# A hybrid decoder layer on eight cores: gated heads first, gate projection on four column tiles, banded keys projected once, silu from exp and ln

### What is the reference?

```python
proj = jnp.einsum('bsd,de->bse', x, w_in)          # d = 2048
q_g, k_g, v_g, g_g, gk_lo, q_s, k_s, v_s = jnp.split(proj, pts, axis=-1)
# 4 gated heads, dk = 128, dv = 256; gk_lo has rank 16
gk = log_sigmoid(gk_lo @ w_gk2 + b_gk) / 16
gla = chunked_gated_linear_attention(q_g, k_g, v_g, gk)   # state (128, 256) per head
gla = rmsnorm(gla) * norm_w * silu(g_g)
# banded attention: 16 query heads, 2 key heads of 64, window 128, a sink per head
swa = banded_attention(q_s, k_s, v_s, sinks)
mix = concat(gla, swa) @ w_out
x = layer_norm(2 ** 0.25 * x + mix)
h = square(relu(x @ w_up))                          # 2048 -> 8192
x = layer_norm(2 ** 0.25 * x + h @ w_down)
```

### What was edited?

- The 16 columns of the gate's first projection are padded to 32, and its 16 pieces of the 2048 inputs go to four groups of 32 output columns of TensorE's array, four pieces in each; the second gate product has the weights four times below each other, so that it adds the four partial sums. It then reads 128 rows where it read 16.
- The banded keys are projected once, with both heads in one product, and copied from PSUM into the two halves of `ksT`; before they were projected twice over, a head at a time. The banded values are projected feature by token and transposed; before they were projected token by feature. The weights of both, with the gate's, lie in one array, and the first short pass loads the gate's 512 columns alone.
- The output gate is made from exp, ln, exp on ScalarE and a product on VectorE in the place of ScalarE's silu.
- The order in a full pass: banded queries of the first group, the gated heads with the first banded group beside them, then the banded queries of the second group with the last gated head's chunks beside them; the second group's blocks run under those and under the first eight units of the output projection. The residual rows of the first four blocks are loaded ahead of the second group's queries.
- The recorder keeps track of pieces of 256 bytes in the two large activation buffers.

The diff, cut to its core (the arrays made on the host are laid out to suit):

```diff
-GRAIN = {"small": 4, "bnst": 96, "negcC": 32, "eC": 32}
+GRAIN = {"xreg0": 256, "xreg1": 256, "small": 4, "bnst": 96, "negcC": 32, "eC": 32}
...
-w_kv = din("w_kv", [2, 128, 4096])
+w_kv = din("w_kv", [128, 4608])
...
-w_gk2 = din("w_gk2", [16, 512])
+w_gk2 = din("w_gk2", [128, 512])
...
-gkloT = EY[0:16, 0:1024]
+gkloT = EY[:, 0:1024]
+vsT_h = [tmpr_t[:, i, 0:256].bitcast(BF16) for i in range(2)]
...
         for kc in range(16):
             mm(out_ap, xT[:, kc, t * 128:(t + 1) * 128], wv[:, kc, c0:c0 + n], kc == 0, kc == 15)
 
+    def ks_copies(bk, c0, n):
+        for g in range(2):
+            for d in range(2):
+                cp("dve" if g else "act", ksT[d * 64:(d + 1) * 64, g, c0:c0 + n], bk[g * 64:(g + 1) * 64, 0:n])
+
     def misc():
-        w1i, w1 = load_w(w_kv[0], 16, 256)
-        w0i, w0 = load_w(w_kv[1][:, 0:2304], 16, 144)
+        need = full or pi == 1
+        if need:
+            w1i, wall = load_w(w_kv, 1, 4608)
+            w1 = wall[:, 0, 0:4096].rearrange("p (k n) -> p k n", n=256)
+            wg1 = wall[:, 0, 4096:4608].rearrange("p (k n) -> p k n", n=32)
+        else:
+            w1i, wg1 = load_w(w_kv[:, 4096:4608], 16, 32)
         issue_x(8)
         for half in range(2):
+            hs = slice(half * 512, (half + 1) * 512)
             bk = next_bank()
-            proj_fm(w0, 128, 16, half, bk)
-            cp("act", gkloT[:, half * 512:(half + 1) * 512], bk[0:16, :])
-            yield
+            for j in range(4):
+                for i in range(4):
+                    mm(bk[32 * i:32 * (i + 1), :], wg1[:, 4 * i + j, :], xT[:, 4 * i + j, hs], j == 0, j == 3)
+            cp("act", gkloT[:, hs], bk[:, :])
+            if not full:
+                yield
             if full:
-                for g in range(2):
-                    bk = next_bank()
-                    proj_fm(w1, g * 128, 128, half, bk)
-                    cp("act", ksT[:, g, 128 + half * 512: 128 + (half + 1) * 512], bk[:, :])
-                    yield
+                bv = next_bank()
+                proj_fm(w1, 128, 128, half, bv)
+                cp("dve", vsT_h[half], bv[:, :])
+                yield
             elif pi == 1 and half == 1:
-                for g in range(2):
-                    bk = next_bank()
-                    for kc in range(16):
-                        mm(bk[:, 0:128], w1[:, kc, g * 128:(g + 1) * 128], xT[:, kc, 896:1024], kc == 0, kc == 15)
-                    cp("act", ksT[:, g, 1024:1152], bk[:, 0:128])
                 bk = next_bank()
-                proj_tm(w0, 0, 128, 7, bk[:, 0:128])
+                for kc in range(16):
+                    mm(bk[:, 0:128], w1[:, kc, 0:128], xT[:, kc, 896:1024], kc == 0, kc == 15)
+                ks_copies(bk, 1024, 128)
+                bk = next_bank()
+                proj_tm(w1, 128, 128, 7, bk[:, 0:128])
                 cp("act", vs[:, 8, :], bk[:, 0:128])
                 yield
             for h in range(4):
                 bk = next_bank()
-                mm(bk[:, :], wgk2_b[:, h * 128:(h + 1) * 128], gkloT[:, half * 512:(half + 1) * 512], True, True)
+                mm(bk[:, :], wgk2_b[:, h * 128:(h + 1) * 128], gkloT[:, hs], True, True)
                 tf = tmpf[(h * 2 + half) % 4]
                 act(tf, bk[:, :], AF.Exp, bias=negb[:, h:h + 1], scale=-1.0)
                 act(tf, tf, AF.Ln, bias=1.0)
-                P.add("dve", lambda hh, o=c_f[:, h, half * 512:(half + 1) * 512], d0=pat_f[:, :], d1=tf:
+                P.add("dve", lambda hh, o=c_f[:, h, hs], d0=pat_f[:, :], d1=tf:
                       hh.tensor_tensor_scan(o, d0, d1, 0.0, ALU.mult, ALU.add), [pat_f[:, :], tf],
-                      [c_f[:, h, half * 512:(half + 1) * 512]])
+                      [c_f[:, h, hs]])
             if full:
                 yield
                 bk = next_bank()
+                proj_fm(w1, 0, 128, half, bk)
+                ks_copies(bk, 128 + half * 512, 512)
+                yield
+                bkb = next_bank()[:, :].bitcast(BF16)
                 for j in range(4):
-                    proj_tm(w0, 0, 128, half * 4 + j, bk[:, j * 128:(j + 1) * 128])
-                cp("act", vs[:, 1 + half * 4: 5 + half * 4, :], bk[:, :].rearrange("p (t e) -> p t e", t=4))
+                    tr(bkb[:, j * 128:(j + 1) * 128], vsT_h[half][:, j * 128:(j + 1) * 128])
+                cp("act", vs[:, 1 + half * 4: 5 + half * 4, :], bkb[:, 0:512].rearrange("p (t e) -> p t e", t=4))
             yield
-        release_w(w0i)
         release_w(w1i)
         ts(negcC[:].rearrange("p h c -> p (h c)"),
            c_f.rearrange("p h (c t) -> p (h c) t", t=128)[:, :, 127], -1.0 / 16.0, None, ALU.mult, ALU.bypass)
...
             tf = tmpf[2 + tq % 2]
-            act(tf, bk[:, :], AF.Silu)
+            act(tf, bk[:, :], AF.Exp, scale=-1.0)
+            act(tf, tf, AF.Ln, bias=1.0)
+            act(tf, tf, AF.Exp, scale=-1.0)
+            tt(tf, tf, bk[:, :], ALU.mult)
             tt(gw[:, tq * 2:tq * 2 + 2, :], tf.rearrange("p (t e) -> p t e", t=2),
...
     def swa_proj(g):
-        for pr in range(2):
-            wi, wv = load_w(w_qs[g * 2 + pr], 16, 256)
-            for half in range(2):
-                for cc in range(2):
-                    c = pr * 2 + cc
-                    bk = next_bank()
-                    proj_fm(wv, cc * 128, 128, half, bk)
-                    cp("dve" if c % 2 else "act", qsT[g][:, c, half * 512:(half + 1) * 512], bk[:, :])
-                    if half == 1 and cc == 1:
-                        release_w(wi)
-                    yield
+        wq2 = [load_w(w_qs[g * 2 + pr], 16, 256) for pr in range(2)]
+        for half in range(2):
+            for c in range(4):
+                bk = next_bank()
+                proj_fm(wq2[c // 2][1], (c % 2) * 128, 128, half, bk)
+                cp("dve" if c % 2 else "act", qsT[g][:, c, half * 512:(half + 1) * 512], bk[:, :])
+                if half == 1 and c % 2:
+                    release_w(wq2[c // 2][0])
+                yield
 
...
 
     if first_own:
         act(sinkexp[:], sinkexp[:], AF.Exp)
-    swa = chain(swa_blocks(0), swa_blocks(1))
     old = chain(*late)
     late.clear()
     drive(misc(), (old, 1.0))
     drive(old)
-    drive(swa_proj(0))
-    drive(swa_proj(1), (swa, 1.0))
-    drive(gla_proj(0), (swa, 1.0))
-    g0, g1, g2, g3 = [gla_chunks(h) for h in range(4)]
-    drive(gla_proj(1), (swa, 0.5), (g0, 1.0))
-    drive(g0)
-    drive(gla_proj(2), (swa, 0.5), (g1, 1.0))
-    drive(g1)
-    drive(swa)
-    if pi == 0:
-        carry()
-    proj3 = gla_proj(3)
-    for _ in range(9):
-        advance(proj3)
-        advance(g2)
-    drive(proj3, (g2, 1.0), (g3, 1.0))
-    drive(g2)
-
     def load_res(t):
         dma("sp", f"z{t}", acc[t], x_own[tok0 + t * 128: tok0 + (t + 1) * 128, :], [], [acc[t]])
+
+    drive(swa_proj(0))
+    b0, b1 = swa_blocks(0), swa_blocks(1)
+    g0, g1, g2, g3 = [gla_chunks(h) for h in range(4)]
+    drive(gla_proj(0), (b0, 0.75))
+    drive(gla_proj(1), (b0, 0.4), (g0, 1.0))
+    drive(g0)
+    drive(gla_proj(2), (b0, 0.3), (g1, 1.0))
+    drive(g1)
+    drive(b0)
+    drive(gla_proj(3), (g2, 1.0))
+    drive(g2)
+    for t in range(4):
+        load_res(t)
+    qs1 = swa_proj(1)
+    for i in range(8):
+        advance(qs1)
+        advance(g3)
+        if i % 4 == 3:
+            advance(g3)
+        if i >= 4:
+            advance(b1)
+            advance(b1)
+    drive(qs1)
+    drive(g3)
 
     wo = {}
     wov = {}
...
         for t in range(4):
             op_unit(q, t)
-            if q == 0:
-                advance(g3)
-            if q == 1 and t == 0:
-                drive(g3)
+            if q < 2:
+                advance(b1)
+            if q == 1 and t == 3:
+                drive(b1)
+                if pi == 0:
+                    carry()
                 load_affine(0)
                 for t2 in range(4, 8):
...
-w_kv = np.zeros((2, 128, 4096), f)
-w_kv[0] = tiles(np.concatenate([ks[:, 0:64], ks[:, 0:64], ks[:, 64:128], ks[:, 64:128]], axis=1), 16, 256)[0]
-w_kv[1, :, 0:2304] = tiles(np.concatenate([vsw, gk], axis=1), 16, 144)[0]
+w_kv = tiles(np.concatenate([ks, vsw], axis=1), 16, 256)[0]
+w_gk1 = np.zeros((128, 16, 32), f)
+w_gk1[:, :, 0:16] = tiles(gk, 16, 16)[0].reshape(128, 16, 16)
+gk2 = np.zeros((4, 32, 512), f)
+gk2[:, 0:16] = np.asarray(w_gk2[0], f)
```

More of the change, by code:

```diff
@@ L220, in build_program @@
         pat_f = sb("pat_f", [128, 512], F32)
-        wgk2_b = sb("wgk2_b", [16, 512], BF16)
+        wgk2_b = sb("wgk2_b", [128, 512], BF16)
         negb = sb("negb", [128, 4], F32)
@@ L707, in do_pass @@
                             wov[q, kh] = out
-                for t in range(4):
-                    load_res(t)
                 def op_unit(q, t):
@@ L930, in host_layout @@
     common = {
-        "w_kv": w_kv,
+        "w_kv": np.concatenate([w_kv, w_gk1.reshape(128, 512)], axis=1),
         "w_qs": tiles(qs, 16, 256),
         "w_gla": w_gla,
```

(2 more changed lines are left out.)

### Where does the old version spend its time?

The page is one execution under the profiler, slowest core; times in us unless marked ns, Lnnn a source line. Parts: engine busy times, 40 slices in busy tenths (PEclk is TensorE's granted clock), DMA queues, the critical chain, the costliest instruction groups (busy, mean ns, idle before and its releaser), DMA issues.

```text
span 3004.2 us, 39462 instructions; the slowest of 8 cores (2995.8 to 3004.2 us)
## 1 busy us (share of the span) xinstructions
PE 2839.3 (95%) x15376; PEld 1444.4 (48%) x15376; DVE 981.9 (33%) x1424; ACT 651.7 (22%) x1333; POOL 131.6 (4%) x239
## 2 busy tenths in 40 slices
PE   3999999879999999999999999979999999999997
PEld 1766466534444444444444466634444444444443
DVE  2233344355222122221236544346221222122237
ACT  2133466413100100100101466513100100100100
POOL 1110000000000000000000000000000000000000
PEclk8999999999999999999999999989999999999998
DMA  9775544644546545545567533553434434434443
GB/s 148 107 118 81 75 67 58 115 122 85 84 61 92 73 69 86 76 73 79 82 101 145 127 71 57 101 139 81 76 69 84 83 58 92 77 62 93 71 74 122
DMA packets 52534, 265.53 MB, mean 88 GB/s; under 512 B 4848, under 2 KB 21504, under 8 KB 23168
## 3 DMA queue, kind: packets, MB, share of 16 engines
q0 software_dynamic: 46016, 220.66, 46.1%
q1 hardware_dynamic: 6336, 42.35, 4.2%
HBM read 466.85 MB, written 16.78 MB: 161 GB/s over the span
## 4 chain that ended last, share of the span: by engine, by line
PE 84%; DVE 5%; DMA 4%; ACT 3%; issue 3%; POOL 0%; DVEq 0%; ACTq 0%; SPq 0%; POOLq 0%
PE ps L283 83%; DVE racc L314 3%; DMA racc<-x_own 2%; DMA xreg<-xT_prev 2%; ACT L303 1%; PE ps L286 1%; ACT rext L303 1%; DVE S_f L314 1%; ACT racc L303 1%; DVE rext L306 0%; DVE racc L306 0%; ACT rexu L303 0%; DMA wring<-w_down 0%; ACT small L303 0%; DVE rexu L314 0%
## 5 line engine op out<-in xcount | busy, mean ns | idle before, releaser
L283 PE MATMUL ps<-wring,xreg 128*128 128x512 bf16 (+2 forms) x7952 | 1382.0, 335 | 6.8 <-DMA wring<-w_down 5.7
L283 PE MATMUL ps<-xreg,wring 128*128 128x512 bf16 (+1 forms) x5664 | 1237.9, 380 | 48.0 <-DMA wring<-w_kv 34.5
L283 PEld LDWEIGHTS ps<-wring,xreg 128*128 128x128 bf16 x7952 | 769.7, 99 | 601.6 <-issue 33.8
L283 PEld LDWEIGHTS ps<-xreg,wring 128*128 128x128 bf16 (+1 forms) x5664 | 548.6, 98 | 719.0 <-issue 73.9
L303 ACT ACTIVATE tmpr<-ps 128x512 f32<-128x512 f32 (+1 forms) x320 | 177.8, 556 | 1392.5 <-PE ps L283 1390.7
L306 DVE TENSOR_TENSOR xreg<-tmpr 128x512 bf16<-128x512 f32 x256 | 177.3, 692 | 704.8 <-ACT tmpr L303 704.8
L306 DVE TENSOR_TENSOR racc<-racc,ps 128x512 f32<-128x512 f32 x192 | 131.8, 687 | 445.2 <-PE ps L283 445.2
L314 DVE SCALAR_TENSOR_TENSOR racc<-racc,ps 128x512 f32<-128x512 f32 x128 | 87.8, 686 | 286.2 <-PE ps L283 259.0
L314 DVE SCALAR_TENSOR_TENSOR racc<-racc,small,rext 128x2048 f32<-128x2048 f32 x64 | 149.8, 2346 | 9.0 <-DVE racc L314 4.4
L303 ACT ACTIVATE small<-small 128x1 f32<-128x1 f32 x192 | 38.8, 202 | 365.9 <-DVE small L722 357.0
L283 PE MATMUL ps<-xreg 128*128 128x512 bf16 x512 | 112.9, 382 | 0.0
(11 more groups left out here) (73 smaller groups left out, 877.0 us busy)
## 6 DMA issues: line engine op xcount, KB each, us to landing
wring<-w_up POOLq DMA_DIRECT2D x64, 1024.0 KB, 10.8
wring<-w_down POOLq DMA_DIRECT2D x64, 1024.0 KB, 10.6
wring<-w_gla POOLq DMA_DIRECT2D x32, 1024.0 KB, 10.7
racc<-x_own SPq DMA_DIRECT2D x16, 1024.0 KB, 16.7
y<-racc SPq DMA_DIRECT2D x16, 1024.0 KB, 5.0
xreg<-xT_prev POOLq DMA_DIRECT2D x16, 512.0 KB, 16.0
xreg<-xT_own POOLq DMA_DIRECT2D x16, 512.0 KB, 16.6
wring<-w_qs POOLq DMA_DIRECT2D x8, 1024.0 KB, 12.9
```

The costliest lines, as they stand in the source:

```text
L283: P.add("pe", lambda h: h.matmul(out, lhsT=lhsT, rhs=rhs, start=start, stop=stop), [lhsT, rhs], [out])
```

### How long did it take before?

| | before |
|---|---|
| median of 3 runs | 3002.75 us (2998.94 to 3334.57) |
| the profiled execution's own time | 3005.74 us |
| span in the profile, slowest core | 3004.2 us (cores 2995.8 to 3004.2) |
| TensorE busy | 2839.3 us, 95% of the span, 15376 matmuls |
| VectorE busy | 981.9 us, 33% |
| ScalarE busy | 651.7 us, 22%, of it 66.7 us in 52 table loads |
| granted TensorE clock, mean by core | 0.982 to 0.985 |

### What was predicted before the run?

TensorE, busy 95% of the span, was taken as the bound. About 30 us less work, 27 us less waiting and 5 us of low clock sum to 62 us saved: 2941 us, range 2918 to 2968.

### What happened to the run time?

Faster: a run takes 1.1% less time than it did.

| | before | after |
|---|---|---|
| median | 3002.36 us (2998.94 to 3334.57, 4 runs) | 2969.39 us (2969.02 to 2970.32, 4 runs) |
| ratio to before | 1 | 0.9894, 95% interval 0.9875 to 0.9914 |
| span in the profile, slowest core | 3004.2 us (core 2) | 2967.9 us (core 4; core 2 2967.8) |
| granted TensorE clock by core | 0.982 to 0.985 | 0.985 to 0.988 |
| ScalarE table loads, with the one at the start | 53 | 1 |

A forecast was written before the change was run, and what follows sets the result against it.

The forecast's parts named there:

- The step that failed: Both full passes, gate and banded keys: keys projected once save 14 us, gate on four column tiles saves 10 us.
- the 30 forecast: Whole kernel, TensorE: work falls by about 30 us, from keys, gate products and the two short passes.
- The second short pass: Gate products of the second short pass: four column tiles save some 5 us.
- The column tiles: Gate's first projection: four tiles overlap, bringing a gate product from 3.5 to 0.9 us, 2.6 us per half.
- The first short pass: Kernel start: gains about 1 us, since the DMA waits of 34.5 and 12.3 us only move.
- The waits of the chunks: End of gated stages: new order and fewer table loads save half of TensorE's 52.6 us wait, 27 us.
- 5 us of low clock: Behind the saved waits for the gated chunks: 5 us of low clock also saved.
- The rival that was feared: 32 gate steps: tiles run serially, ScalarE sets pace, table loads stay; 14 us saved, 40 lost, about 3030; no separate chance.

### Why was the prediction wrong?

The forecast was 2941 us, with 2968 us as its upper bound; measured were 2969.4 us against 3002.4 us. The direction was right and the forecast gain of 62 us about double the measured one.

**The main cause of the outcome.** The change gains on TensorE's path from two sides: in each full pass some 14 us in the stage of the gated heads, mostly because more of the chunks is covered by projections (the order alone brought 11.4 and 15.6 us there on core 2), and 10.6 us in the gate, key and value projections, but only in the first full pass. In the last pass that stage became 3.3 us longer although TensorE had 10.7 us less to do in it, because a wait that had been hidden came to light. ScalarE's first exp there writes a temporary in the place of a result of the pass before that is still being normalised and stored, and cannot start until 20 us after the stage began, before as after. With less work to fill that time TensorE waited 14.5 us. With the four temporaries moved to another buffer, and nothing else, the kernel took 2958.9 us, 10.5 us less, and the stage 10.7 us less than before the change; the same move in the kernel before left its time as it was (ratio 0.9994).

**The step that failed** is the one that counted the removed work in full in both full passes: "Projecting the keys once saves one sixteen per half, 4 x 3.5 = 14 us over two full passes" and "2.6 us in each of four halves of the full passes, 10 us". The two prices come to 12 us a pass, and the first full pass gave 10.6; the last one lost 3.3. The prices were nearly right, the count of halves was not. TensorE did lose the work: with the projections changed alone its busy time fell by 28 us, against the 30 forecast, but that kernel was only about 10 us faster (2992.9 us). Core 2 gained 36.4 us by its trace, 25.6 short of the forecast; this one stage makes 15.3 of them, the stages behind the heads 4.0, the heads' stages 3.2, the second short pass 1.9 and the first full pass's gate 1.4. The forecast took the two full passes to be alike. They are alike as programs, but the last one starts while the norm and the stores of the pass before still run, and the trace before had the sign of it: ScalarE idle for 9.27 us until a store landed, with TensorE busy beside it. That idle time cost nothing then, but it is what TensorE's work ran into once it shrank.

**The second short pass,** over the second 1024 of the tokens ahead, was forecast to gain 5 us and gave 3.1. The saving of its first gate product counts: ScalarE's first exp starts 2.8 us after the pass's start for 5.0 before (core 2). From there ScalarE and VectorE work through the same exps, lns and scans, 14.3 us for 14.9, and the saving of the second gate product is lost in them: TensorE waits 2.6 us for ScalarE's copies where the work had been.

**The column tiles,** four groups of 32 output columns for the gate's first projection, did nearly what was forecast (0.9 us): sixteen matmuls of the gate fell from 3.6 us to between 1.0 and 1.4 us. The Trainium skill, "TensorE: Matmul & The Clock Gate", Part 3, in its table of measured speedups, gives 2.38 times for three tiles of 32 columns. The trace agrees in kind, with 2.6 to 3.6 times for four.

**The first short pass** was forecast to gain 1 us, and gave 1.2 up to its first key product. The gate's weights came 10 us earlier (wait 24.2 us for 34.5), but the last tokens came about when they had come before (59.4 us after the start for 60.5 on core 2, with waits of 26.9 us for 12.3): the transfers, not TensorE, set the end.

**The waits of the chunks** were taken at 27 us saved, half of 52.6, and 5 us of low clock behind them: 32 us. Measured are 28.8 us over the two heads' stages, and that this is so near is in part luck. The waits for the chunks fell by 15.8 us only, to 36.8; all of TensorE's waits in those stages fell by 20.9 us (61.4 to 40.5 on core 2), and the rest, some 8 us, is shorter time of the same matmuls, at a granted clock of 0.98 for 0.97. The order alone, with projections and silu as before, brought about 20 us of the kernel's time (2982.7 us). With silu put back into the changed kernel 44 table loads of 1.283 us came back, but 64 activations went, and the kernel took only some 3 to 5 us more, which is not clear of noise.

**The rival that was feared,** ScalarE setting the pace with two more activations in each gate step, did not come, for neither of its conditions held: the tiles did overlap, and the table loads went. ScalarE's busy time fell from 651.7 to 622.6 us, because the loads (66.7 us) weighed more than the activations (an estimated 40 us, 64 of 0.63 us).

Left open: the stages of the output projection's second half, the norms and the MLP became 1.7 and 2.3 us longer (core 2). With the temporaries moved, the first of the two took 987.9 us again, as before the change; nothing was run on them for themselves. That kernel, at 2958.9 us, is still 18 us over the forecast.

### What carries over to other kernels?

Before work is taken off the busiest engine, look at what the other engines of that stage wait for, in each repetition of it: the stage cannot become shorter than its longest wait that the work was hiding. A buffer that is reused while its old content is still being finished and stored is such a wait, and it shows in the trace before as idle time of an engine that seems not to matter. Where one repetition runs beside the tail of the stage before it, price it by itself.

### What did the runs show of the hardware that had not been expected?

A store of one megabyte of a finished block was slow to land: the store of the third block in the first full pass took 12.4 us from issue to landing after the change and 13.7 us before (core 2), where the page after gives a median of 3.9 us for all 16 stores. In that window weights for the next stages were on the way too; that they slowed it was not tried.

The table loads cost less than their length. Putting silu back brought 44 of them, 56.5 us of ScalarE's time, in the place of 64 activations (an estimated 40 us), and the kernel took only some 3 to 5 us more, which is not clear of noise. ScalarE is busy for only a fifth of the span. The Trainium skill, "ScalarE: Activation LUTs", section "What ACT_TABLE_LOAD costs", gives 1283 ns for a load, which every row here shows, and with its drain about 2.66 us. By that figure 44 loads would be an estimated 117 us of ScalarE, and nearly all of that would have been hidden in this kernel; no row here shows the drain by itself.
